# Stick-breaking attention on TensorE: keys on the partitions with sums by matmul, against queries on the partitions with a scan

**Profiler page.** The page is one execution under the profiler, slowest core; times in us unless marked ns, Lnnn a source line. Parts: engine busy times, 40 slices in busy tenths (PEclk is TensorE's granted clock), DMA queues, the critical chain, the costliest instruction groups (busy, mean ns, idle before and its releaser), DMA issues.

```text
span 2980.6 us, 36188 instructions
## 1 busy us (share of the span) xinstructions
PE 2870.9 (96%) x13519; PEld 2235.7 (75%) x13536; DVE 1507.4 (51%) x1789; ACT 947.7 (32%) x1536; POOL 803.3 (27%) x498
## 2 busy tenths in 40 slices
PE   6999999999999999999999999999999999999998
PEld 5888885666577776778888888887787777877766
DVE  6454556644543336454334444333426665377764
ACT  4322226655600003231212211122224444254441
POOL 5312203422333331113332332331121111221225
PEclk8999999999999999999999999999999999999999
DMA  5200100000111111001111111111201001000023
GB/s 191 92 22 22 43 8 15 22 21 19 66 49 47 43 44 36 29 15 57 43 49 49 46 46 49 48 43 43 85 23 37 16 22 26 11 6 6 16 102 118
DMA packets 166337, 128.57 MB, mean 43 GB/s; under 512 B 19264, under 2 KB 150048, under 8 KB 165968
## 3 DMA queue, kind: packets, MB, share of 16 engines
q1 hardware_dynamic: 164816, 118.55, 13.2%
q10 hardware_dynamic: 1408, 8.50, 0.7%
HBM read 114.20 MB, written 12.65 MB: 43 GB/s over the span
## 4 chain that ended last, share of the span: by engine, by line
PE 86%; DVE 7%; ACT 2%; issue 1%; DMA 1%; POOL 1%; SPq 0%; ACTq 0%; DVEq 0%; POOLq 0%
PE ps L753 21%; PE ps L754 20%; PE ps L755 20%; PE ps L2854 2%; PE ps L2570 2%; PE ps L2694 2%; PE ps L2561 2%; PE ps L665 1%; PE ps L2492 1%; PE ps L2553 1%; PE ps L2462 1%; PE ps L2749 1%; DVE max_parts L2116 1%; PE ps L2950 1%; PE ps L2951 1%
## 5 line engine op out<-in xcount | busy, mean ns | idle before, releaser
L753 PE MATMUL ps<-NH,w_high 128*128 128x512 f32 (+2 forms) x1992 | 771.1, 387 | 13.8 <-POOL w_low L1111 8.0
L754 PE MATMUL ps<-NL,w_high 128*128 128x512 f32 (+2 forms) x1992 | 772.8, 388 | 0.0
L755 PE MATMUL ps<-NH,w_low 128*128 128x512 f32 (+2 forms) x1992 | 769.5, 386 | 0.0
L1109 POOL CAST w_high<-w_raw 128x1024 fp32r<-128x1024 f32 x193 | 208.9, 1082 | 1939.3 <-PE ps L755 1166.8
L1111 POOL TENSOR_TENSOR w_low<-w_raw,w_high 128x1024 fp32r<-128x1024 f32 x193 | 481.8, 2496 | 15.5
L753 PEld LDWEIGHTS ps<-NH,w_high 128*128 128x128 f32 x1992 | 376.4, 189 | 101.6 <-issue 10.7
L755 PEld LDWEIGHTS ps<-NH,w_low 128*128 128x128 f32 x1992 | 376.7, 189 | 76.8
L754 PEld LDWEIGHTS ps<-NL,w_high 128*128 128x128 f32 x1992 | 375.8, 189 | 77.3
L858 DVE TENSOR_TENSOR hT<-hT,ps 128x1024 f32<-128x1024 f32 x168 | 205.0, 1221 | 227.5 <-PE ps L755 227.5
L753 PE MATMUL ps<-act_high,w_high 128*128 128x512 f32 x352 | 141.5, 402 | 2.9 <-DVE act_low L1997 2.9
L755 PE MATMUL ps<-act_high,w_low 128*128 128x512 f32 x352 | 139.2, 396 | 0.0
(11 more groups left out here) (410 smaller groups left out, 5261.5 us busy)
## 6 DMA issues: line engine op xcount, KB each, us to landing
w_raw<-in_w_in SPq DMA_DIRECT2D x69, 512.0 KB, 3.8
w_raw<-in_w_up SPq DMA_DIRECT2D x44, 512.0 KB, 3.8
w_raw<-in_w_out SPq DMA_DIRECT2D x24, 512.0 KB, 3.4
w_raw<-in_w_down SPq DMA_DIRECT2D x22, 512.0 KB, 3.7
w_raw<-in_w_xkv SPq DMA_DIRECT2D x8, 512.0 KB, 5.6
x_in<-in_x SPq DMA_DIRECT2D x8, 512.0 KB, 9.2
residual_spill<-hT SPq DMA_DIRECT2D x1, 4096.0 KB, 13.6
hT<-residual_spill ACTq DMA_DIRECT2D x1, 4096.0 KB, 13.1
```

The lines of the kernel that those rows point to most:

```text
L753: nc.tensor.matmul(o, wh, xh, start=start, stop=False)
L754: nc.tensor.matmul(o, wh, xl, start=False, stop=False)
L755: return nc.tensor.matmul(o, wl, xh, start=False, stop=stop)
L1109: nc.gpsimd.tensor_copy(WH[slot][:, :], w_raw[slot][:, :]).then_inc(w_high, 1)
```

**Starting point.**

| what | value |
|---|---|
| time, median of 3 runs | 2986.89 us (2985.53 to 4855.94) |
| the profiled execution: its span | 2980.6 us |
| its mean granted TensorE clock | 0.986 |
| TensorE matmul busy | 2870.9 us, 96% |
| VectorE busy | 1507.4 us, 51% |
| ScalarE busy | 947.7 us, 32% |
| GpSimd busy | 803.3 us, 27% |
| chain that ended last | TensorE 86%, VectorE 7%, ScalarE 2% |

**Task.**

```python
def stick_breaking(q, k, v):
    # A[t,s] = sigmoid(z_ts) * prod_{s<j<t} (1 - sigmoid(z_tj)), z = q.k / sqrt(d)
    ...
        z = jnp.einsum('bhqd,bshd->bhqs', qblk, kf)
        tq = t0 + jnp.arange(BLOCK)
        mask = kpos[None, :] < tq[:, None]
        log_keep = jnp.where(mask, jax.nn.log_sigmoid(-z), 0.0)
        after = lax.cumsum(log_keep, axis=3, reverse=True) - log_keep
        a = jnp.where(mask, jnp.exp(jax.nn.log_sigmoid(z) + after), 0.0)
        return jnp.einsum('bhqs,bshd->bhqd', a, vf)
```

**Patch.** Queries on the partitions, a reversed scan, transposed weights.

A unit is now a block of 128 queries by up to four blocks of keys of one head (24 units a pair, as before, 72 blocks of 128 by 128 as before). ScalarE makes two sigmoids of the scores, of minus z (the share kept) and of z (the share taken). VectorE multiplies up the kept shares from the last key to the first with one scan of two inputs, started from the column to the right. GpSimd multiplies the taken share by the scan's row, one column over. TensorE transposes the products, 128 by 128 at a time, into a bank of their own, ScalarE copies that to SBUF, and TensorE multiplies with the values, one matmul per block, with the values of a head set beside 64 zero columns. The banks taken by a pair are 48 instead of 24, the scores run three units ahead, and the eight filler matmuls (`busy`) at the start of a pair's units, the triangle and the accumulators are gone.

```diff
@@ -90,13 +90,39 @@
 def sb_units():
 
     out = []
-    for s in range(8):
-        out.append((0, 1, 7 - s, 0, s))
-        out.append((1, 1, 7 - s, 1, s))
-        if s % 2 == 0:
-            out.append((0, 0, 3 - s // 2, 2, s // 2))
-            out.append((1, 0, 3 - s // 2, 3, s // 2))
+    for t in range(NT):
+        n = t + 1
+        cuts = [(0, n)] if n <= 4 else [(n // 2, n - n // 2), (0, n // 2)]
+        for k, per in cuts:
+            for h in range(2):
+                out.append((h, t, k, per, k + per == n))
     return out
+
+
+SB_LEAD = 3
+
+
+def sb_order():
+
+    n = len(sb_units())
+    out, unit = [], 0
+    for x in range(SB_LEAD):
+        out.append(("s", x, unit))
+        unit += 1
+    for x in range(n):
+        out.append(("t", x, unit))
+        unit += 1
+        if x + SB_LEAD < n:
+            out.append(("s", x + SB_LEAD, unit))
+            unit += 1
+        if x:
+            out.append(("pv", x - 1, None))
+    out.append(("pv", n - 1, None))
+    assert unit == SB_BANKS
+    return out
+
+
+SB_BANKS = 48
...
-            triR = sb("neg_tri_r", [P, P], F32R, s)
-            xS = [sb(f"xS{n}", [P, HALF], F32, s) for n in range(4)]
-            spH = [sb(f"sb_soft_high{n}", [P, HALF], F32R, s) for n in range(3)]
-            spL = [sb(f"sb_soft_low{n}", [P, HALF], F32R, s) for n in range(3)]
-            aS = [sb(f"aS{n}", [P, HALF], F32, s) for n in range(3)]
-            accS = [sb(f"accS{n}", [P, HALF], F32, s) for n in range(4)]
+            wS = [sb(f"sb_keep{n}", [P, HALF], F32, s) for n in range(3)]
+            bS = [sb(f"sb_take{n}", [P, HALF], F32, s) for n in range(3)]
+            eS = [sb(f"sb_left{h}", [P, T + P], F32, s) for h in range(2)]
+            aS = [sb(f"sb_turned{n}", [P, HALF], F32, s) for n in range(3)]
+            zeroS = sb("sb_zero_row", [P, HALF], F32, s)
...
-                    pool.wait_ge(s_zero, i * 2 + (q + 1))
+                    U, n0 = SB_BANKS * q, i * 48 + (24 * q + 4)
                     for n in range(24):
-                        h, half, j, chain, step_ = SBU[n]
-                        c0 = sb_first(n)
-                        pool.wait_ge(s_sp, n0 + (n + 1))
-                        pool.wait_ge(s_tri, n0 + (n + 1))
-                        pool.wait_ge(s_acc, n0 + n)
+                        h, t, k, per, own = SBU[n]
+                        w, lo, hi = per * P, k * P, (k + per) * P
+                        pool.wait_ge(s_left, n0 + n + 1)
+                        pool.wait_ge(unit_free[SB.bank(U + s_score[n])], SB.units_before(i, U + s_score[n]) + 1)
                         pool.nop(nofuse=True)
-                        if j:
-                            acc = accS[chain][:, c0:HALF]
-                            nc.gpsimd.tensor_tensor(acc, acc, xS[n % 4][:, c0:HALF], ALU.add).then_inc(s_acc, 1)
-                        else:
-                            nc.gpsimd.sem_inc(s_acc, 1)
+                        nc.gpsimd.tensor_tensor(bS[n % 3][:, 0:w], bS[n % 3][:, 0:w], eS[h][:, lo + 1:hi + 1], ALU.mult)\
+                            .then_inc(s_a, 1)
...
-                    for n in range(24 + 2):
-                        if n < 24:
-                            c0 = sb_first(n)
-                            x = xS[n % 4][:, c0:HALF]
-                            act.wait_ge(unit_done, SB.unit(i, U + n) + 1)
-                            if q or n >= 4:
-                                act.wait_ge(s_lo, n0 + n - 3)
-                                act.wait_ge(s_acc, n0 + n - 3)
-                            else:
-                                act.wait_ge(s_lo, n0)
-                                act.wait_ge(s_acc, n0)
-                            act.nop(nofuse=True)
-                            nc.scalar.activation(x, bank[SB.bank(U + n)][:, c0:HALF], ACT.Abs).then_inc(s_abs, 1)
-                            act.wait_ge(s_abs, n0 + n + 1)
-                            nc.scalar.activation(x, x, ACT.Exp, scale=-1.0).then_inc(s_e, 1)
-                            act.wait_ge(s_e, n0 + n + 1)
-                            nc.scalar.activation(x, x, ACT.Ln, bias=1.0).then_inc(s_l, 1)
-                        if n >= 2:
-                            m = n - 2
-                            c0 = sb_first(m)
-                            act.wait_ge(s_tri, n0 + m + 1)
-                            if m >= 3:
-                                act.wait_ge(s_pv, n0 + (m - 2))
-                            else:
-                                act.wait_ge(s_pv, n0)
-                            b = SB.bank(U + m)
-                            nc.scalar.activation(aS[m % 3][:, c0:HALF], bank[b][:, c0:HALF], ACT.Exp)\
-                                .then_inc(unit_free[b], 1)
+
+                    def keep_take(n):
+                        h, t, k, per, own = SBU[n]
+                        b = SB.bank(U + s_score[n])
+                        act.wait_ge(unit_done, SB.unit(i, U + s_score[n]) + 1)
+                        act.nop(nofuse=True)
+                        nc.scalar.activation(wS[n % 3][:, 0:per * P], bank[b][:, 0:per * P], ACT.Sigmoid, scale=-1.0)\
+                            .then_inc(s_keep, 1)
+                        nc.scalar.activation(bS[n % 3][:, 0:per * P], bank[b][:, 0:per * P], ACT.Sigmoid)\
+                            .then_inc(unit_free[b], 1)
+
+                    keep_take(0)
+                    keep_take(1)
+                    for n in range(24):
+                        if n + 2 < 24:
+                            keep_take(n + 2)
+                        per = SBU[n][3]
+                        b = SB.bank(U + s_turn[n])
+                        act.wait_ge(unit_done, SB.unit(i, U + s_turn[n]) + 1)
+                        act.wait_ge(s_pv, n0 + max(n - 2, 0))
+                        act.nop(nofuse=True)
+                        nc.scalar.activation(aS[n % 3][:, 0:per * P], bank[b][:, 0:per * P], ACT.Copy)\
+                            .then_inc(unit_free[b], 1)
...
-            def soft_parts(n0, n):
-                c0 = sb_first(n)
-                dve.wait_ge(s_sp, n0 + n + 1)
-                if n >= 3:
-                    dve.wait_ge(s_tri, n0 + (n - 2))
-                else:
-                    dve.wait_ge(s_tri, n0)
-                nc.vector.tensor_copy(spH[n % 3][:, c0:HALF], xS[n % 4][:, c0:HALF]).then_inc(s_hi, 1)
-                dve.wait_ge(s_hi, n0 + n + 1)
-                nc.vector.tensor_tensor(spL[n % 3][:, c0:HALF], xS[n % 4][:, c0:HALF],
-                                        spH[n % 3][:, c0:HALF].bitcast(F32), ALU.subtract).then_inc(s_lo, 1)
-
             link(nc.vector.memset(sQL[0][HD:P, :].bitcast(F32), 0.0))
             link(nc.vector.memset(sQL[1][0:HD, :].bitcast(F32), 0.0))
-            link(nc.vector.tensor_copy(triR[:, :], neg_tri))
+            link(nc.vector.memset(zeroS[:, :], 0.0))
+            link(nc.vector.memset(vS[:, :, HD:P], 0.0))
...
-                    dve.wait_ge(s_tri, n0)
-                    dve.wait_ge(s_acc, n0)
-                    for chain in range(4):
-                        r = nc.vector.memset(accS[chain][:, :], 0.0)
-                    r.then_inc(s_zero, 1)
-                    dve.wait_ge(s_zero, i * 2 + q + 1)
+                    dve.wait_ge(s_a, n0)
+                    for h in range(2):
+                        r = nc.vector.memset(eS[h][:, P:T + P:P], 1.0)
+                    r.then_inc(s_one, 1)
+                    dve.wait_ge(s_one, i * 2 + q + 1)
                     wait_done(dve, SB, i, J + 3)
-                    nc.vector.tensor_copy(vS[:, :, :].rearrange("p a b -> p (a b)"), pair[SB.slot(J + 3)])\
+                    nc.vector.tensor_copy(vS[:, :, :].rearrange("p t (s d) -> p t s d", s=3)[:, :, 0:3:2, :],
+                                          pair[SB.slot(J + 3)].rearrange("p (t s d) -> p t s d", s=2, d=HD))\
                         .then_inc(job_free[SB.slot(J + 3)], 1)
-                    for n in range(1, 24 + 1):
-                        if n >= 1:
-                            m = n - 1
-                            c0 = sb_first(m)
-                            dve.wait_ge(s_l, n0 + m + 1)
-                            x = xS[m % 4][:, c0:HALF]
-                            nc.vector.scalar_tensor_tensor(x, bank[SB.bank(U + m)][:, c0:HALF], 0.0, x,
-                                                           ALU.max, ALU.add).then_inc(s_sp, 1)
-                            soft_parts(n0, m)
-
-
+                    for n in range(24):
+                        h, t, k, per, own = SBU[n]
+                        w, lo, hi = per * P, k * P, (k + per) * P
+                        e = eS[h]
+                        dve.wait_ge(s_keep, n0 + n + 1)
+                        if n >= 2:
+                            dve.wait_ge(s_a, n0 + n - 1)
+                        rev = lambda t_: t_[:, ::-1]
+                        nc.vector.tensor_tensor_scan(rev(e[:, lo:hi]), rev(wS[n % 3][:, 0:w]), zeroS[:, 0:w],
```

(146 more changed lines are left out.)

**Forecast.** TensorE was taken to bound the kernel; each of four attention stretches would fall from 59.0 to 44 us, saving 15 us each, 60 in all, to 2927 us, and 2925 without the triangle cast and a constant load; range 2900 to 2958.

**Outcome.** New time over old: 0.985, so faster.

| what | before | after |
|---|---|---|
| time, median | 2986.21 us | 2941.18 us (2939.18 to 2943.0, 4 runs) |
| ratio to before | | 0.985, 95% interval 0.9836 to 0.9865 |
| span of the profiled execution | 2980.6 us | 2938.4 us |
| a pair's stretch, first score to last value product | 59.0 us, four times | 47.2, 47.4, 47.1, 47.9 us |

The likeliest outcome by its chances, faster by over 2% (0.52), didn't come; the one with 0.43, within 2%, did. One of the four executions of the kernel before took 4855.94 us: it counts in the median above but not in the ratio, and the other three took 2984.57 to 2986.89 us.

The account below looks back on a forecast made before the run.

Parts of the forecast that it names:

- What bounded the kernel before: Attention of each pair of heads: TensorE on the chain of waits throughout, 59.0 us a stretch, 3.05 us per 512-wide unit.
- The new ledger of TensorE and ScalarE: Attention after the change: per 512-wide unit TensorE 1.85 us, ScalarE 1.79 us; 34 and 35 us a pair, about level.
- filling, draining and waits: Each pair's stretch: 4.5 us to fill, 2 us to drain, 3 us for waits among the small first units.
- the triangle's cast and a constant load: Both go with the change, taking the forecast from 2927 to 2925 us.
- scan and product side by side: Full unit in attention: GpSimd's product takes 1.29 us; the scan, priced by no row, bounds only if over 1.8 us.
- The rival: Attention: GpSimd slows or crossing outlasts three buffers; full unit stays 3.05 us, draining adds 3 us a pair: 2999 us; no separate chance.
- The waits and the three buffers: Attention: a unit's path crosses all four engines with only three buffers; 3 us a pair added for waits among small first units.

**Why the prediction was right in its sign and its range, and 16 us too far.**

- **What bounded the kernel before.** The prediction said TensorE, in four stretches of 59.0 us, one for each pair of heads. That held: with the float32 carry matmul left out of the kernel before, it took 2964.16 us instead of 2984.42; with one of ScalarE's four passes left out, 2981.7, which is no measurable difference. So the main cause of the measured gain of 45 us is work taken off TensorE: its busy time in a pair's stretch fell from 57.5 to 39.8 us in the mean, and the stretch from 59.0 to 47.4. Leaving out the carry alone brought 6.3 us a pair of its 12.0, and TensorE then waited for VectorE's splitting (17.8 us of waits in a pair, 3.0 before). The whole change, which takes that splitting and ScalarE's fourth pass away too, brought 11.6. That the rest came within reach because they went is argued from these waits, not shown by a run.
- **The new ledger of TensorE and ScalarE.** The prediction gave a 512-wide unit 1.85 us on TensorE and 1.79 on ScalarE, and a pair 44 us: 34 to 35 of work and 9.5 for filling, draining and waits. Once scan and product no longer hindered each other, with the scan's row of zeros in PSUM, a pair took 42.0 us and the kernel 2920.46 us. The sum was near, in part by luck: TensorE was busy for 38.4 us of the 42.0, over 4 more than the ledger had, and idle for 3.6, where 9.5 were set aside. The 2 us for the triangle's cast and a constant load did come: the first stretch starts at 452.98 us instead of 455.03.
- **The step that failed: scan and product side by side.** The prediction held the scan harmless below 1.8 us for a full unit and put GpSimd's product at 1.29 us, each on its own engine, and so gave their overlap no cost. Unhindered they take 1.28 and 1.10 us, well below. But the scan reads two tensors from SBUF (the kept shares and a row of zeros) while the product reads SBUF on GpSimd, and the one that starts second is held until the first has ended: scans took up to 2.03 us and products up to 2.11. By turns they need 2.02 us for a full unit (two in 4.04 us), more than TensorE's 1.85 or ScalarE's 1.79, and became the chain of waits. So a pair took 47.4 us in the mean instead of the 44 forecast, 14 us in four pairs and most of the 16 that were missed. What the turns cost in full is 21 us: the same kernel with only the zeros moved to PSUM takes 2920.46 us instead of 2941.18. The Trainium skill has the rule, in "SBUF — State Buffer", section "Who interferes with whom", and these runs agree: with one of the scan's two inputs out of SBUF, no scan took over 1.282 us. The trace before had a warning as well, a cast of 0.43 us that took 1.41 under GpSimd's add, though that cast reads only one tensor.
- **The rival.** "If GpSimd slows under the scan" was the right mechanism, but it was priced at a full unit of 3.05 us and 2999 us in all, above the stated range of 2900 to 2958. The unit came to 2.02.
- **The waits and the three buffers.** The scan's 25.5 us of waits for the product looked like a lack of buffers. With a second row for the scan's output of each head they fell to 1.8 us, and the time stayed at 2943.2 us: the 512-wide products grew instead, from 1.50 to 1.72 us in the mean.
- **The clock.** Without the filler matmuls TensorE is idle for 2.4 us ahead of the first transposes, and shortly after it the granted clock fell to 0.5 (1.2 GHz), for 3.4 us in three of the stretches and 6.8 us in the fourth. The mean over a stretch is 0.96 and 0.93, where it was 1.00. With the filler put back it was 1.00 again, the four stretches were 1.4 us shorter together, and the time was 2943.49 us. That is no gain: scans and products, not TensorE, still set the end of a stretch.
- **What the prediction left out.** The first dense product between the second and the third pair starts 3.1 us late ("issue" in the trace, no releaser); before the change it started without a gap. TensorE's loop body has grown (290 matmul records a pair instead of 217), and in the gap the trace has a packet of 16 KB in the DMA queue for instructions (q8, from 581.3 us on for 1.0 us), a queue that carries nothing around the same point of the kernel before (603 to 609 us). That points to the fetching of code; no run tests it. All the variants of the changed kernel have this gap. In four of them (with a second row per head, with the product on VectorE, with the filler, with the zeros in PSUM) the clock was 0.5 for part of the dense products behind it, and from the second pair to the third it was up to 2.7 us longer; in the changed kernel's own profiled execution the clock stayed at 1.00. The unchanged stages behind the attention took 3.6 us more in that execution (2192.9 against 2189.3 us). They vary between executions: 2195.1 and 2193.6 us in the two runs that cut down the kernel before, 2190.3 with the zeros in PSUM. So these 3.6 us can't be put down to the change.

**What to carry to other kernels.**

When work is spread over VectorE and GpSimd, don't take the larger of the two times before you have looked at how many inputs each VectorE instruction reads from SBUF. Where it is two and GpSimd reads SBUF at the same moment, reckon with turns, close to the sum of the two times. One input is no safe sign either: a cast with one was held here too. A constant operand (zeros, ones) can be the second input; moved to PSUM it cost a memset of 0.49 us a pair and brought 0.7% of this kernel. And when two engines that wait for each other both show instructions of varying length, take away the shared resource before adding buffers.

**What the runs showed of the hardware.**

- The scan of two tensors takes 1.280 us for 512 columns and 1.013 for 384, 2.1 ns per column; the multiply of the same shapes on VectorE 0.692 and 0.559 us, 1.04 ns per column. By the Trainium skill, "DVE: opcode table, instruction layouts, handler registers and perf-mode slots", section "Datapath and trigger behaviour", the built-in scan runs at half throughput; the two slopes agree.
- Turns aren't quite the sum: 1.28 + 1.10 = 2.38 us unhindered, 2.02 by turns. A held product ended 0.89 us after the scan that held it, where it takes 1.10 unhindered, and a held scan 1.08 us after the product, where it takes 1.28. So about 0.2 us of each goes on while it is held.
- The scan is as fast with its second input in PSUM (1.280 us) as with it in SBUF and GpSimd all but silent (1.278 us).
- A cast of one 128x512 tensor on VectorE took 1.41 us when it began under a GpSimd add of 1.27 us, and 0.43 with GpSimd idle.
